# Griffin and mLSTM layer, MLP stage: operand forms loaded straight into their buffers, three of them stored as two parts; squaring shared by two engines; residual rows taken in late

## The chip, the cores and the metric

The kernel runs on one core of a Trainium2 chip. The metric is the device time of one execution in microseconds (us). Engines: PE is TensorE (matmuls), DVE is VectorE, ACT is ScalarE, POOL is GpSimd, SP is SyncE, which only issues DMAs. An engine's name with q (ACTq, SPq) is its instruction queue issuing a DMA.

## The reference

One step of a one-layer hybrid encoder over 1024 prompt columns and 64 sample columns (with a gap of 4: COLS = 1092). The first two thirds of the time are the input projection, an RG-LRU branch, an mLSTM branch and their merge. The change lies in the channel mixer that follows:

```python
x = x + mix @ w_out
hmlp = jax.nn.relu(rmsnorm(x, norm_mlp) @ w_up)      # 1024 -> 4096
x = x + (hmlp * hmlp) @ w_down                       # 4096 -> 1024
y = rmsnorm(x, norm_final)
```

## The kernel before

All data are float32. A product of float32 accuracy is made of three matmul passes: each operand is split into a high part (a copy that rounds to the type fp32r, made on ACT) and a low part (value minus high part, made by a subtraction on DVE for activations and on POOL for weights), and hi*hi, lo*hi and hi*lo are summed in PSUM.

The mixer's two matrix products use seven products of half-size blocks instead of eight (a Strassen-Winograd scheme). The columns are cut into two halves of HALF = 548 columns. B11, B12, B21, B22 are the four quarters of an activation (row half by column half), and the **forms** are B11, B21, B22 and the combinations T1 to T4 (T4 takes B21 in). A form is [128, 4, 548]: four blocks of 128 rows, each as a high and a low part. Products P1 to P7 multiply one weight form by one activation form; the order on PE within a **unit** is P5 (T1), P6 (T2), P2 (B21), P7 (T3), P1 of the next unit (B11), P3 (B22), P4 (T4), each of 24 matmuls. Four units r = 0 to 3 are a **group**. Groups 0, 1, 2, 3 are the up projection (the forms of x stay in SBUF); groups 4, 5, 6 are down products whose operands are the squared hidden activations of up groups 0, 1, 2. The fourth down group's product is the **last projection**: a plain product (L1131) with the whole operand last_x, followed by the final norm.

Each engine runs its own instruction list in order, and semaphores couple them. What matters here:

- PE (`unit`, L1048): P7 waits until DVE has emptied P4 of the unit before; P1 (in the last unit, which has no P1, P3) waits for the two **partials**; P4 waits for the quarter of P2.
- DVE, each unit: `partials` (L2238: P6 plus the copied P1 into snap2, then P5 plus that into snap4, which lies in the tile small), then four output quarters as P2, P7, P3, P4 finish. In groups 0 to 3 each quarter is squared through `relu2` (max with 0 times itself), and in groups 0 to 2 three combinations T1, T2, T4 are formed by four additions or subtractions. In groups 4 to 6 `mixed` multiplies each quarter by the norm's factor (tmp row 3) and adds it to acc, into which the residual x2 was loaded beforehand.
- ACT, each unit: seven high parts of weight forms (`w_form`), the copy of P1 out of PSUM (`copy1`), and in one place (step 3) the two DMAs of `store`, which write the seven forms of the unit before, unsplit, to DRAM (hid_forms). ACT's list has numbered steps: step 0 follows the high part for P7, 1 for P1, 2 for P3, 3 for P4, 4 for the next P5, then come `copy1` and the next P6, step 5, the next P2, and step 6. `w_form` of a product waits for the product four places ahead of it.
- POOL, each unit: four weight combinations and seven low parts of weights; 14 to 16 of the 21.3 us of a unit. At the end it splits the 16 weight chunks of the last projection (L781, L784).
- From one group to the next, in r = 3 of the old and r = 0 of the new, the activation forms are exchanged. SP loads each stored form in two halves (**pieces**) into one of three staging buffers (`stage`), ACT copies the piece to form_hi (`staged_hi`), DVE subtracts into form_lo (`staged_lo`), and the staging buffer is then free for the piece three further on. DVE has these at the following places:

```python
if r == 3 and step == 0:          # ahead of partials
    if v <= DOWN_GROUPS:
        staged_lo(v, T1)
        staged_lo(v, T2)
...
if r == 0 and step == 0 and v > 1:
    staged_lo(v - 1, T4)
```

For the last projection the rows of last_x go the same way (`last_pieces`, `last_hi`, `last_lo`). In the first unit of group 0 DVE also builds T3, B22 and T4 of x from acc.

## Time and profile before

| | |
|---|---|
| time, median of 3 runs | 2244.81 us (2244.59 to 2246.16) |
| time of the profiled execution | 2246.67 us |
| its span in the profile | 2244.9 us |
| mixer, first matmul to last matmul of group 6 | 1477.6 to 2130.8 us |
| last projection | 2130.9 to 2236.1 us, then 8.8 us of final norm and store |

The span is from the first to the last instruction, and the execution has 1.8 us around it. A time in a row is from the start of the span.

### The profile page before, as it was taken

How to read it: one execution, taken by the hardware profiler on the slowest of the kernel's cores; microseconds unless marked ns; L12 is line 12 of the kernel's file. 1: busy time of each engine (PE TensorE's matmuls, PEld its weight loads, DVE VectorE, ACT ScalarE, POOL GpSimd, SP SyncE). 2: the span in 40 equal slices, each digit the busy share in tenths (PEclk: the TensorE clock that was granted, in tenths of full speed). 3: DMA queues.
4: the chain of work that ended last, by engine and by line, in shares of the span. 5: the costliest groups of instructions: out<-in, count | busy, mean ns of one | idle time of the engine just before them, and what ended most of it. 6: DMA issues, size and time to landing. Idle time of an engine off the chain costs nothing.

```text
span 2244.9 us, 37278 instructions
## 1 busy us (share of the span) xinstructions
PE 2160.8 (96%) x14230; PEld 2130.5 (95%) x14230; DVE 1524.6 (68%) x1578; ACT 667.2 (30%) x850; POOL 1144.8 (51%) x783
## 2 busy tenths in 40 slices
PE   7999999999999999999999998989999999898998
PEld 6999999999999999999999998979999999898988
DVE  6576767165757667676757546477777578989866
ACT  4443434113223232323232212232222242433322
POOL 4556555342434334243434243458777768787660
PEclk9999999999999999999999998999999999999999
DMA  3212113431211111121212124423434564433312
GB/s 123 67 58 67 57 57 103 148 95 43 76 55 52 60 47 60 47 64 43 67 45 74 37 84 131 129 80 123 153 128 144 181 199 166 148 105 126 113 61 81
DMA packets 88577, 207.53 MB, mean 92 GB/s; under 512 B 8848, under 2 KB 14096, under 8 KB 87472
## 3 DMA queue, kind: packets, MB, share of 16 engines
q1 hardware_dynamic: 62960, 132.58, 19.2%
q10 hardware_dynamic: 25536, 73.83, 9.7%
q8 instruction: 56, 0.92, 0.2%
q14 instruction: 25, 0.20, 0.0%
HBM read 157.03 MB, written 49.34 MB: 92 GB/s over the span
## 4 chain that ended last, share of the span: by engine, by line
PE 75%; DVE 13%; issue 5%; ACT 3%; DMA 2%; POOL 2%; DVEq 0%; SPq 0%; ACTq 0%; POOLq 0%
PE ps L809 42%; PE ps L1032 21%; PE ps L1131 3%; DVE vt L1709 2%; PE ps L930 2%; DVE acc L1712 2%; DVE form_lo L1712 2%; PE ps L958 1%; DVE tmp L1712 1%; PE ps L976 1%; PE ps L979 1%; DVE snap L1712 1%; ACT vt L1141 1%; DVE xm_lo L1712 1%; PE ps L984 1%
## 5 line engine op out<-in xcount | busy, mean ns | idle before, releaser
L687 POOL TENSOR_TENSOR w_hi<-w_raw,ones 128x512 fp32r<-128x512 f32 x218 | 264.9, 1215 | 837.3 <-PE ps L809 809.1
L809 PE MATMUL ps<-u_hi,w_hi 128*128 128x364 f32 x1560 | 348.1, 331 | 17.1 <-POOL w_lo L690 9.6
L690 POOL TENSOR_TENSOR w_lo<-w_raw,w_hi 128x512 fp32r<-128x512 f32 x218 | 348.3, 1598 | 17.1
L809 PE MATMUL ps<-u_hi,w_lo 128*128 128x364 f32 x1560 | 344.8, 329 | 0.0
L809 PE MATMUL ps<-u_lo,w_hi 128*128 128x364 f32 x1560 | 344.3, 329 | 0.0
L809 PEld LDWEIGHTS ps<-u_hi,w_hi 128*128 128x128 f32 x1560 | 271.0, 189 | 19.6 <-issue 10.6
L809 PEld LDWEIGHTS ps<-u_lo,w_hi 128*128 128x128 f32 x1560 | 271.7, 188 | 0.0
L809 PEld LDWEIGHTS ps<-u_hi,w_lo 128*128 128x128 f32 x1560 | 271.6, 188 | 0.0
L1032 PE MATMUL ps<-form_hi,hi 128*128 128x274 f32 x784 | 169.8, 299 | 27.2 <-DVE small L1712 17.0
L1032 PE MATMUL ps<-form_hi,w_hi 128*128 128x274 f32 x776 | 163.9, 292 | 6.9 <-DVE small L1712 6.5
L1032 PE MATMUL ps<-form_hi,lo 128*128 128x274 f32 x784 | 168.0, 297 | 0.0
L1032 PE MATMUL ps<-form_lo,hi 128*128 128x274 f32 x784 | 167.9, 296 | 0.0
L1032 PE MATMUL ps<-form_hi,w_lo 128*128 128x274 f32 x776 | 162.6, 291 | 0.0
L1032 PE MATMUL ps<-form_lo,w_hi 128*128 128x274 f32 x776 | 162.4, 291 | 0.0
L1032 PEld LDWEIGHTS ps<-form_hi,hi 128*128 128x128 f32 x784 | 130.0, 198 | 28.8 <-DVE small L1712 17.9
L1032 PEld LDWEIGHTS ps<-form_hi,w_hi 128*128 128x128 f32 x776 | 123.6, 190 | 8.5 <-DVE small L1712 7.2
L1032 PEld LDWEIGHTS ps<-form_lo,hi 128*128 128x128 f32 x784 | 129.0, 197 | 0.0
L1032 PEld LDWEIGHTS ps<-form_hi,lo 128*128 128x128 f32 x784 | 128.7, 196 | 0.0
L1032 PEld LDWEIGHTS ps<-form_hi,w_lo 128*128 128x128 f32 x776 | 123.9, 191 | 0.0
L1032 PEld LDWEIGHTS ps<-form_lo,w_hi 128*128 128x128 f32 x776 | 123.4, 190 | 0.0
L1709 DVE SCALAR_TENSOR_TENSOR acc<-acc 128x548 f32<-128x548 f32 (+1 forms) x72 | 99.6, 1383 | 10.8 <-ACT acc L1141 9.5
L1712 DVE TENSOR_TENSOR acc<-ps,acc 128x1092 f32<-128x1092 f32 x64 | 82.4, 1287 | 35.3 <-PE ps L809 35.3
(286 smaller groups left out, 4511.6 us busy)
## 6 DMA issues: line engine op xcount, KB each, us to landing
w_raw<-in_w SPq DMA_DIRECT2D x290, 256.0 KB, 2.6
stage<-hid_forms SPq DMA_DIRECT2D x42, 548.0 KB, 4.0
rstd<-in_w SPq DMA_DIRECT2D x42, 256.0 KB, 2.7
hid_forms<-acc ACTq DMA_DIRECT2D x12, 822.0 KB, 6.6
bc<-out_rows ACTq DMA_DIRECT2D x8, 1092.0 KB, 6.1
hid_forms<-stage ACTq DMA_DIRECT2D x6, 1096.0 KB, 4.4
hid_forms<-acc ACTq DMA_DIRECT2D x6, 1096.0 KB, 4.4
acc<-in_x_t SPq DMA_DIRECT2D x8, 546.0 KB, 8.3
```

Source lines behind the costliest of these rows:

```text
L687: nc.gpsimd.tensor_tensor(w_hi[:, c, :], w_raw[:, c, :], one, ALU.mult).then_inc(s_whi, 1)
L690: nc.gpsimd.tensor_tensor(w_lo[:, c, :], w_raw[:, c, :], w_hi[:, c, :].bitcast(F32), ALU.subtract).then_inc(s_wlo, 1)
L809: mm = nc.tensor.matmul(slots[slot][:, t, :], w, r(k)[:, t * TW:(t + 1) * TW], start=(k == 0 and n == 0), stop=(k == last_k and n == 2))
L930: mm = nc.tensor.matmul(out, l, r, start=(cb == 0 and n == 0), stop=(cb == 1 and n == 2))
L958: nc.tensor.matmul(ps[:, c % 2, 0:VW], kt[:, c % 2, :], vt3[:, c, :], start=True, stop=True).then_inc(m_u_mm, 1)
L976: nc.tensor.matmul(out, vt3[:, c, j * P:(j + 1) * P], sw[:, c % 2, 0:n], start=True, stop=state is None)
L979: nc.tensor.matmul(out, state[:, j * P:(j + 1) * P], bc[:, 1, t0:t0 + n], start=False, stop=True)
L984: nc.tensor.matmul(ps[:, 3 + c % 2, 2 * P:2 * P + n], ones[:], (zw if c else sw)[:, c % 2, 0:n], start=True, stop=True).then_inc(m_o_mm, 1)
L1032: mm = nc.tensor.matmul(out[:, t, :], l, x[:, k, t * HT:(t + 1) * HT], start=(k == 0 and n == 0), stop=(k == 3 and n == 2))
L1131: mm = nc.tensor.matmul(out, l, x, start=(k == 0 and m == 0), stop=(k == KB - 1 and m == 2))
L1709: V.scalar_tensor_tensor(out, in0, scalar, in1, op0, op1).then_inc(inc, 1)
L1712: V.tensor_tensor(out, in0, in1, op).then_inc(inc, 1)
```

## The change

1. Each form is loaded whole (1.12 MB) by a DMA that ACT issues, straight into the form's own buffers, with no staging. B11, B21, T3 and B22 (RAW) are loaded unsplit into the low buffer, then ACT copies the high part and DVE subtracts in place. T1, T2 and T4 (SPLIT) were stored as two parts, and both are loaded: two DMAs, no work on ACT or DVE. Each load waits for the product that used the buffer last.
2. For that the up units make the parts: ACT a high part of each of the three combinations (`sum_hi`, steps 1, 2, 3 of the next unit), DVE three subtractions (`sums_lo`). `store` moves from step 3 to step 6 and writes ten quarters in four DMAs instead of seven in two.
3. Two of four quarters (of P2 and P7) are squared on ACT, by Relu and then Square; DVE keeps the other two.
4. DVE's list: partials come ahead of the operands' low parts; P4's quarter and the last combination of a unit are taken at the start of the next unit.
5. Groups 4 to 6: group 4 writes quarters straight into acc (`direct`), groups 5 and 6 add to it, with no multiplication. Then `row(n)` (new, on DVE) multiplies each whole row of 1092 columns by the norm's factor and adds the residual, which SP loads row by row: rows 0 and 1 after unit r = 1 of group 6, rows 2 and 3 after r = 2, rows 4 to 7 within the first tile of the last projection.
6. last_x is loaded in four pairs of rows by ACT; DVE's `last_lo` pairs stand behind partials and between the quarters of the last unit.
7. First unit of group 0: the order of small operations on ACT and DVE is new (T4's combinations alternate with its low parts; `copy1` stands after seven other ACT operations; one norm sum comes later).

The diff, cut to its core (`form_counts`, sizes and the semaphores' bookkeeping are left out):

```diff
-ADDS = 8
+ADDS = 4
 QUARTERS = 7
+RAW, SPLIT = (B11, B21, T3, B22), (T1, T2, T4)
...
+STORED_HI = 3
+KEPT = FORMS + 3
+UNIT_STORES = 64
...
-    hid_q = [quarters(stage[:].rearrange("p a c -> p (a c)"), 0, 4), quarters(acc_flat, 3, 4)]
-    hid_t = [quarters(acc_flat, 0, 3), quarters(acc_flat, 7, 3)]
+    hid_q = [quarters(stage[:].rearrange("p a c -> p (a c)"), 0, 4), quarters(acc_flat, 5, 4)]
+    hid_t = [quarters(acc_flat, 0, 3), quarters(acc_flat, 9, 3)]
+    hid_h = [(quarters(acc_flat, 3 + 9 * j, 2), quarters(stage[:].rearrange("p a c -> p (a c)"), 4 + j, 1))
+             for j in range(2)]
...
+        def row(n):
+            if n < 2:
+                for j in range(2):
+                    sp.wait_ge(h_st[j], FORMS_STORED)
+                sp.wait_ge(o_st, 16 * KB)
             else:
-                sp.wait_ge(s_nlo, n - STAGES - 2 * FORMS * DOWN_GROUPS + (LO_LAST + 1))
-            return stage[:, s, :], h_in[s]
-        def pieces(v, first, end):
-            for n in range(first, end):
-                f, half = n // 2, n % 2
-                dst, inc = stage_free(piece(v, f, half))
-                src = forms_d[FORMS * (v - 1) + STORED[f], :, 2 * half:2 * half + 2, :]
-                sp.dma_start(dst, src.rearrange("p j c -> p (j c)")).then_inc(inc, 16)
-        def last_pieces(first, end):
-            for n in range(first, end):
-                dst, inc = stage_free(piece(DOWN_GROUPS + 1, 0, 0) + n)
-                sp.dma_start(dst[:, 0:COLS], hid_d[n]).then_inc(inc, 16)
-        def residual(first):
-            sp.dma_start(acc[:, first:first + 4, :], x2_d[first:first + 4].rearrange("j p c -> p j c"))\
-                .then_inc(g_in[first // 4], 16)
+                sp.wait_ge(f_row, 2 * (n - 2) + 2)
+            sp.dma_start(stage[:, n % 2, 0:COLS], x2_d[n]).then_inc(g_in[n % 2], 16)
...
-                    pieces(v, 0, 3)
-                elif r == 0 and v > 1:
-                    pieces(v - 1, 3, 5)
-                elif r == 1 and v > 1:
-                    pieces(v - 1, 13, 14)
                 late21_12(group, r)
-                if r == 0 and v > 1:
-                    pieces(v - 1, 5, 13)
...
+                if group == ALL_GROUPS - 1 and r in (1, 3):
+                    row(r - 1)
+                    row(r)
         for c in range(2 * KB):
+            if c in (2, 3, 10, 12):
+                row({2: 4, 3: 5, 10: 6, 12: 7}[c])
...
+        def upper_half(j):
+            a(t4_f[:, j, :], acc[:, j, SECOND], ACT.Copy, o_e, scale=gain2(j))
         scaled_half(KB - 1)
         half_hi(B21, 3, acc[:, KB - 1, FIRST], KB - 1)
+        upper_half(0)
         combined_hi(KB - 1)
         act.wait_ge(w_add, 3)
         a(w_his[2], wsum[:], ACT.Copy, v_hi)
+        for j in range(1, 4):
+            upper_half(j)
+        square(KB - 1)
+        act.wait_ge(r_raw12, 16)
+        a(w_his[3], raw12, ACT.Copy, v_hi)
         act.wait_ge(s_mm, 1)
...
+            act.wait_ge(h_step, FORMS * (4 * group + r) + 7)
+            th, t_hi2 = hid_h[r % 2]
+            for src, first, n in ((hid_q[r % 2], 0, 4), (hid_t[r % 2], 4, 3), (th, 7, 2), (t_hi2, 9, 1)):
+                dst = forms_d[bass.ds(KEPT * group + first, n)][:, :, r, :]
                 act.dma_start(dst.rearrange("f p c -> p f c"), src).then_inc(h_st[r % 2], 16)
...
+        def relu2(group, r, i):
+            u, ap = 4 * group + r, hid_out(group, r)[(0, 3)[i]]
+            act.wait_ge(s_q, QUARTERS * u + (3, 4)[i])
+            a(ap, ap, ACT.Relu, h_sq)
+            act.wait_ge(h_sq, 4 * u + 2 * i + 1)
+            a(ap, ap, ACT.Square, h_sq)
+        def sum_hi(group, r, i):
+            u, (th, t_hi2) = 4 * group + r, hid_h[r % 2]
+            if i == 0:
+                for stored_hid, count in hid_free(group, r):
+                    act.wait_ge(stored_hid, count)
+            act.wait_ge(h_step, FORMS * u + (1, 3, 4)[i])
+            a((th[:, i, :] if i < 2 else t_hi2[:, 0, :]).bitcast(F32R), hid_t[r % 2][:, i, :], ACT.Copy, h_hi)
+        def load_raw(v, i):
+            f = RAW[i]
+            if i == 0:
+                for j in range(2):
+                    act.wait_ge(h_st[j], 2 * UNIT_STORES * v)
+            act.dma_start(form[f][1][:].bitcast(F32), forms_d[KEPT * (v - 1) + STORED[f]])\
+                .then_inc(raw_in(v, i)[0], 16)
+        def load_split(v, f):
+            done, count = split_in(v, f)
+            if count > 32:
+                act.wait_ge(done, count - 32)
+            for part in range(2):
+                src = forms_d[KEPT * (v - 1) + STORED[f] + (0 if part else STORED_HI)]
+                act.dma_start(form[f][part][:].bitcast(F32), src).then_inc(done, 16)
...
+        def raw_hi(v, i):
+            done, count = raw_in(v, i)
+            act.wait_ge(done, count)
             for half in range(2):
-                n = piece(v, f, half)
-                act.wait_ge(h_in[n % STAGES], 16 * (n // STAGES) + 16)
-                a(form[f][0][:, 2 * half:2 * half + 2, :].rearrange("p j c -> p (j c)"), stage[:, n % STAGES, :],
-                  ACT.Copy, s_nhi)
-        def last_hi(first):
-            for b in range(first, first + 2):
-                n = piece(DOWN_GROUPS + 1, 0, 0) + b
-                act.wait_ge(h_in[n % STAGES], 16 * (n // STAGES) + 16)
-                a(last_x[:, b, 0, :], stage[:, n % STAGES, 0:COLS], ACT.Copy, s_nhi)
+                hi, lo = (form[RAW[i]][part][:, 2 * half:2 * half + 2, :] for part in range(2))
+                a(hi, lo.bitcast(F32), ACT.Copy, s_nhi)
...
+                if step in late_sums[0:3]:
+                    for i in range(3):
+                        if late_sums[i] == step:
+                            sum_hi(*prev, i)
+                if step == 4:
+                    relu2(group, r, 0)
+                    relu2(group, r, 1)
+                elif step == 5 and isinstance(group, int) and group == 0 and r in (1, 2):
+                    norm_out(r)
+                elif step == 6:
+                    store(*prev)
...
+                if (r, step) == (2, 5):
+                    load_raw(v, 0)
+                elif (r, step) == (3, 1):
+                    raw_hi(v, 0)
+                    act.wait_ge(s_mm, index(group, r, P5) + 1)
+                    load_split(v, T1)
+                elif (r, step) == (3, 2):
+                    act.wait_ge(s_mm, index(group, r, P6) + 1)
+                    load_split(v, T2)
+                elif (r, step) == (3, 3):
+                    act.wait_ge(s_mm, index(group, r, P2) + 1)
+                    load_raw(v, 1)
+                elif (r, step) == (3, 4):
+                    act.wait_ge(s_mm, index(group, r, P7) + 1)
+                    load_raw(v, 2)
+                elif (r, step) == (3, 6):
+                    raw_hi(v, 1)
+                    act.wait_ge(s_mm, index(group, r, P3) + 1)
+                    load_raw(v, 3)
...
+            if (r, step) == (0, 0) and v > 1:
+                raw_hi(v - 1, 2)
+            if (r, step) == (0, 1) and v > 1:
+                raw_hi(v - 1, 3)
+                act.wait_ge(s_mm, index(group, r, P5))
+                load_split(v - 1, T4)
...
+        def sums_lo(group, r):
+            u, t, (th, t_hi2) = 4 * group + r, hid_t[r % 2], hid_h[r % 2]
+            dve.wait_ge(h_step, FORMS * u + 4)
+            for i in range(3):
+                dve.wait_ge(h_hi, 3 * u + i + 1)
+                hid_combine(t[:, i, :].bitcast(F32R), t[:, i, :], th[:, i, :] if i < 2 else t_hi2[:, 0, :],
+                            ALU.subtract)
+        def up_unit(group, r, prev, extra=None):
+            q = hid_out(group, r)
             extra = extra if extra is not None else (lambda step: None)
+            hid21(*prev)
+            last_sum(*prev)
+            dve.wait_ge(s_q, QUARTERS * (4 * group + r))
             partials(group, r)
+            sums_lo(*prev)
             for stored_hid, count in hid_free(group, r):
                 dve.wait_ge(stored_hid, count)
-            hid11(group, r, q[0])
+            quarter(group, r, P2, q[0], snap1[:], 2)
             extra(0)
-            hid22(group, r, q[3])
+            quarter(group, r, P7, q[3], snap4, 2)
+            quarter(group, r, P7, snap2[:], snap2[:], 1)
             extra(1)
-            hid12(group, r, q[1])
-            if isinstance(group, int) and u == 0:
-                dve.wait_ge(o_st, 16 * KB)
-            dve.wait_ge(h_step, 8 * u + 3)
-            hid_combine(t[:, 0, :], q[1], q[0], ALU.subtract)
-            dve.wait_ge(h_step, 8 * u + 4)
-            hid_combine(q[1], q[3], q[1], ALU.subtract)
-            dve.wait_ge(h_step, 8 * u + 5)
-            hid_combine(t[:, 1, :], q[1], q[0], ALU.add)
-            hid21(group, r, q[2])
-            dve.wait_ge(h_step, 8 * u + 7)
-            hid_combine(t[:, 2, :], q[2], t[:, 1, :], ALU.subtract)
+            hid12(group, r)
+            hid_sums(group, r)
...
-            if r == 3 and step == 0:
-                if v <= DOWN_GROUPS:
-                    staged_lo(v, T1)
-                    staged_lo(v, T2)
...
+                f = {(3, 1): B11, (3, 4): B21, (3, 5): T3}.get((r, step))
+                if f is not None:
+                    raw_lo(v, f)
+            else:
+                i = {(3, 1): 0, (3, 2): 1, (3, 3): 2, (3, 4): 3}.get((r, step))
+                if i is not None:
+                    last_lo(i)
+            if v > 1 and (r, step) == (0, 1):
+                raw_lo(v - 1, B22)
...
+        def direct(group, r, product, n, half, part, count, over):
+            mm_done(group, r, product)
+            dve.wait_ge(s_q, QUARTERS * (4 * group + r) + max(count, over))
+            tt(as2(acc[:, n, (FIRST, SECOND)[half]]), bank(group, r, product), as2(part), ALU.add, s_q)
...
-            tt(part, part, tmp[:, 3, (FIRST, SECOND)[half]], ALU.mult, h_add)
...
+        def row(n):
+            dve.wait_ge(g_in[n % 2], 128 + 16 * (n // 2) + 16)
+            tt(acc[:, n, :], acc[:, n, :], tmp[:, 3, :], ALU.mult, f_row)
+            dve.wait_ge(f_row, 2 * n + 1)
+            tt(acc[:, n, :], acc[:, n, :], stage[:, n % 2, 0:COLS], ALU.add, f_row)
...
+        for group in range(UP_GROUPS + 1, ALL_GROUPS):
             for r in range(4):
                 u, part1, part2 = 4 * group + r, snap1[:], snap2[:]
-                if group == UP_GROUPS and r % 2 == 0:
-                    dve.wait_ge(g_in[r // 2], 144)
-                operands(group, r, 0)
+                dve.wait_ge(s_q, QUARTERS * u)
                 partials(group, r)
+                operands(group, r, 1)
                 quarter(group, r, P2, part1, part1, 2)
                 mixed(u, part1, 0, 2 * r, 3, 1)
-                operands(group, r, 1)
+                operands(group, r, 2)
                 quarter(group, r, P7, part1, snap4, 2)
                 quarter(group, r, P7, part2, part2, 1)
-                mixed(u, part1, 1, 2 * r + 1, 4, 3)
-                operands(group, r, 2)
+                mixed(u, part1, 1, 2 * r + 1, 4, 2)
+                operands(group, r, 3)
                 quarter(group, r, P3, snap4, snap4, 2)
-                mixed(u, snap4, 1, 2 * r, 6, 5)
-                operands(group, r, 3)
+                mixed(u, snap4, 1, 2 * r, 6, 3)
+                operands(group, r, 4)
                 quarter(group, r, P4, part2, part2, 5)
-                mixed(u, part2, 0, 2 * r + 1, 7, 7)
+                mixed(u, part2, 0, 2 * r + 1, 7, 4)
+                operands(group, r, 5)
+                if group == ALL_GROUPS - 1 and r in (1, 2):
+                    row(2 * r - 2)
+                    row(2 * r - 1)
...
+                if t == 0 and n < 4:
+                    row(4 + n)
```

## Rows read from the trace of the kernel before

**Rows 1.** Part 1 of the page: busy time of each engine over the span.

```profile
PE 2160.8 (96%) x14230; PEld 2130.5 (95%) x14230; DVE 1524.6 (68%) x1578; ACT 667.2 (30%) x850; POOL 1144.8 (51%) x783
```

**Rows 2.** Busy time by stretch: stretch, length, each engine's busy (x instructions), clock, DMA.

```profile
1477.60:1525.00 47.40, 36.41 (x238) 35.04 (x237) 43.49 (x44) 21.11 (x34) 26.47 (x18) 0.86 0.14 46
1700.00:1750.00 50.00, 50.00 (x395) 50.00 (x393) 36.52 (x37) 11.37 (x18) 38.46 (x27) 1.00 0.44 151
1833.00:1860.00 27.00, 23.18 (x165) 22.96 (x164) 24.65 (x22) 14.53 (x18) 15.43 (x10) 0.87 0.74 247
1926.00:1945.00 19.00, 14.54 (x99) 14.54 (x100) 18.44 (x18) 10.27 (x12) 12.67 (x8) 0.82 0.66 203
1953.00:1970.00 17.00, 13.99 (x110) 13.77 (x109) 16.48 (x16) 4.10 (x8) 14.76 (x10) 1.00 0.11 32
2021.00:2040.00 19.00, 14.45 (x99) 14.23 (x98) 18.35 (x18) 9.52 (x12) 12.49 (x7) 0.82 0.63 197
2049.00:2066.00 17.00, 13.94 (x98) 13.72 (x97) 16.45 (x16) 3.38 (x6) 14.94 (x10) 0.90 0.10 32
2118.00:2131.00 13.00, 8.57 (x55) 8.13 (x54) 11.43 (x12) 5.35 (x6) 8.22 (x5) 0.87 0.47 153
1890.00:1895.00 5.00, 5.00 (x42) 5.00 (x41) 4.83 (x6) 1.45 (x3) 4.62 (x3) 1.00 0.97 380
```

**Rows 3.** Waits of PE from 1800 to 2131: total us, times, longest.

```profile
PE ps L1032 <- DVE small L1712: 23.1, 6, 4.5
```

**Rows 4.** DVE's timeline at the first exchange of forms: start, length.

```profile
1832.19 1.97 DVE L1712 TENSOR_TENSOR form_lo<-stage,form_hi 128x1096 fp32r<-128x1096 f32 x1 [2.17 <-ACT form_hi L1141]
1834.77 1.30 DVE L1712 TENSOR_TENSOR form_lo<-stage,form_hi 128x1096 fp32r<-128x1096 f32 x1 [0.61 <-ACT form_hi L1141]
1835.99 0.72 DVE L1712 TENSOR_TENSOR snap<-ps,snap 128x548 f32<-128x548 f32 x1
1836.82 0.73 DVE L1712 TENSOR_TENSOR small<-ps,snap 128x548 f32<-128x548 f32 x1
```

**Rows 5.** Groups on DVE from 1525 to 2130: shapes, count, busy us, mean ns, idle before.

```profile
L1712 DVE TENSOR_TENSOR form_lo<-stage,form_hi 128x1096 fp32r<-128x1096 f32 x42 | 77.3, 1874 | 4.9 <-ACT form_hi L1141 4.3
L1712 DVE TENSOR_TENSOR snap<-ps,snap 128x548 f32<-128x548 f32 x76 | 54.8, 722 | 28.0 <-PE ps L1032 26.8 <-DVE tmp L2314 0.3
L1709 DVE SCALAR_TENSOR_TENSOR acc<-acc 128x548 f32<-128x548 f32 x40 | 52.4, 1309 | 1.0
L1712 DVE TENSOR_TENSOR acc<-acc 128x548 f32<-128x548 f32 x24 | 32.1, 1338 | 0.8
```

**Rows 6.** One tile's instructions: duration in ns, shortest, median, longest.

```profile
L1712 DVE TENSOR_TENSOR form_lo<-stage,form_hi x42: 1287/2274/2398, 1821.1 to 2048.8; 128x1096 fp32r<-128x1096 f32 x42
L1709 DVE SCALAR_TENSOR_TENSOR stage<-stage x24: 711/1344/1832, 1499.4 to 1740.3; 128x548 f32<-128x548 f32 x24
L1141 ACT ACTIVATE form_hi<-stage x42: 1097/1118/1127, 1819.1 to 2046.8; 128x1096 fp32r<-128x1096 f32 x42
```

**Rows 7.** DMA issues: KB each, median us from issue to landing.

```profile
stage<-hid_forms SPq DMA_DIRECT2D x42, 548.0 KB, 4.0
hid_forms<-acc ACTq DMA_DIRECT2D x12, 822.0 KB, 6.6
```

**Rows 8.** Groups on ACT and on POOL from 1525 to 2130, as rows 5.

```profile
L1141 ACT ACTIVATE snap<-ps 128x548 f32<-128x548 f32 x26 | 16.3, 628 | 81.9 <-DVE acc L1712 49.8 <-PE ps L1032 32.0
L704 POOL TENSOR_TENSOR lo<-wsum,hi 128x512 fp32r<-128x512 f32 x40 | 58.3, 1458 | 39.2 <-ACT hi L1141 39.0
```

**Rows 9.** Timelines of PE and ACT in the first unit of group 0.

```profile
1484.54 0.63 ACT L1141 ACTIVATE snap<-ps 128x548 f32<-128x548 f32 x1 [0.41 <-DVE form_lo L1712]
1486.37 0.49 PE L1032 MATMUL ps<-form_hi,hi 128*128 128x274 f32 x2 [2.27 <-issue]
1514.85 0.80 PE L1032 MATMUL ps<-form_hi,hi 128*128 128x274 f32 x2 [6.09 <-DVE form_lo L1712]
1519.53 0.41 PE L1032 MATMUL ps<-form_hi,w_hi 128*128 128x274 f32 x2
```

**Rows 10.** Timelines of DVE and POOL around the start of the last projection.

```profile
2125.21 4.32 DVE L1712 TENSOR_TENSOR last_x<-stage,last_x 128x1092 fp32r<-128x1092 f32 x2
2134.12 1.70 POOL L784 TENSOR_TENSOR last_w<-w_raw,last_w 128x512 fp32r<-128x512 f32 x1
```

More of the change, by code:

```diff
@@ L1672, in late @@
+                last_hid(group, r, step)
+                operands(group, r, step)
             return between
@@ L2311, in recip @@
+        first_unit()
         def recip(step):
@@ L2387, in mixer_add, with mixed @@
+        def mixed(u, part, half, n, count, done):
+            dve.wait_ge(s_q, QUARTERS * u + count)
             if half:
```

337 lines of the change are left out of this document (175 added, 162 removed).

## The prediction

> **What bounds the kernel now.** I read the busy times of the page first: PE is at 96% [rows 1], so only time in which PE stands or is slow can be won. The table by stretch then shows where that is. In the up groups nothing is lost: 395 matmuls in 50 us, 0.1266 us each [rows 2]. A stretch with x matmuls loses its length minus 0.1266x; that counts waits and the slower matmuls behind them, where the granted clock has fallen from 2.4 towards 1.2 GHz (the mean is 0.82 to 0.90 in most of these stretches) [rows 2]:
>
> - start of group 0: 47.4 - 238 x 0.1266 = 17.3
> - into group 4: 27 - 165 x 0.1266 = 6.1
> - into group 5: 6.5 + 3.1 = 9.6
> - into group 6: 6.5 + 4.6 = 11.1
> - last unit of group 6: 13 - 55 x 0.1266 = 6.0
>
> The exchanges of forms thus cost 26.8 us, the last unit 6.0. The waits of PE name one releaser for six of them, the second partial, 23.1 us [rows 3]. DVE's timeline says why it is late: subtractions of pieces stand ahead of the two partials, which themselves take 0.72 and 0.73 [rows 4].
>
> **The up units (items 2, 3).** T0 is the start of a unit's P5; a product takes 24 x 0.1266 = 3.04 us and a unit 21.3. DVE has seven operations that read PSUM (0.72), before also four squares (1.31) and four sums (1.34) [rows 5]: 15.7 us; the trace has 36.52 in 50, or 15.6 in 21.3 [rows 2]. After, two squares and seven sums or differences: 5.0 + 2.6 + 9.4 = 17.0. The latest duty is the partials, wanted at T0+12.2. From the end of P3 of the unit before (T0-3.0) the list is one quarter, a square, three sums, a quarter, a square, a sum, two partials: 0.7 + 1.3 + 4.0 + 0.7 + 1.3 + 1.3 + 1.4 = 10.7, done at T0+7.7: 4.5 us of cover. ACT makes the last of the three high parts behind the high part for P4, at T0+10.4, and the rest of DVE's list ends near 14. ACT gains seven operations at 0.63 [rows 8], 4.4 us, on 11.37 in 50, so 4.9 in 21.3 [rows 2]. Behind the squares wait the next P5's successors, `copy1` and the high part for P6: about T0+16.6, and it is due, with 1.5 of POOL behind it [rows 8], at T0+24.3. The store grows from 1.96 to 2.8 MB; at 380 GB/s [rows 2] plus a landing of some us [rows 7] it is over in about 10 us, and its buffers are wanted 11 us after the issue, with slack behind that. I cost the up groups at 0. If all sums and squares take what the longest of their kind do (1.8, [rows 6]), DVE has 5.0 + 9 x 1.8 = 21.2 us, just a unit.
>
> The Trainium skill, "ScalarE: Activation LUTs", section "Rules for kernel authors", speaks against item 3: relu belongs on VectorE. Here two passes on ACT at 0.63 make 1.3, as much as the 1.31 of one DVE operation, so by that rule nothing is gained by speed and the sum stays at 0, for the moved work runs on the engine that is a quarter busy.
>
> **Exchanges into groups 4, 5, 6 (items 1, 4).** Removed on DVE ahead of the partials: T1, T2 and T4, six subtractions at 1.87 each [rows 5]. The partials now follow P6 directly, at T0+7.6 in the unit r = 3, against 12.2 wanted, so the six waits of [rows 3] go. What is late next are the loads. Ten times 1.12 MB instead of seven: at 380 GB/s, the rate of a stretch with the DMA engines 0.97 busy [rows 2], a load takes 3.0 us, and about five weight loads add 0.7 each. Issued on ACT: B11 at T0-5, T1 at T0+5, T2 at 6.2, B21 at 9.2, T3 at 15. In line they land near 12.5, 19.2, 22.9 and 26.6 (T1, T2, B21, T3). T1 is due at 21.3 and T2 at 24.3: hidden. B21 is due at 27.4: two high halves at 1.12 [rows 6] and two subtractions at 1.87 give 25.9 and 27.8, just hidden. T3 is due at 30.4: behind B21, P4's quarter and an addition DVE ends its halves at 31.7 and 33.6, PE waits 1.3 and then 0.4. B22 (due 38) and T4 (issued 31, landed 38.7, due 41) just fit. With 1.87 this is 1.7 us an exchange; with the median 2.27 [rows 6] 3.5; with loads at 300 GB/s about 5; with 1.29 nothing. I take 2.5, which leans to the median: 7.5 for three, and 26.8 - 7.5 = 19.3 us won. The ends: 27 and 8. ACT blocks at step 6 until B21 has landed, and behind it stand the next high parts for P7 and P1, with 5 and 5 us of cover.
>
> **Last unit and last projection (items 5, 6).** Removed: 48 multiplications in groups 4 to 6, which DVE had time for. Added: 16 operations on 1092 columns, which I price as the subtraction of 1096: 1.87, bounds 1.29 and 2.40 [rows 6]. Their place counts. Rows 2 and 3 are taken in behind P4's quarter of unit r = 2, so in the last unit from T0+2.2 to T0+9.8, and the partials end at 11.3, still ahead of P3 at 12.2. Then last_lo pairs (3.7 each) alternate with the quarters. From T0+9 POOL splits weight chunks without a pause, and there such subtractions took 4.32 for two [rows 10], so I use 2.2: the first pair ends at 15.7, P2's quarter at 16.4 (P4 wants it at 15.2), the second pair near 22, P7's quarters near 23.7, and the last projection may not start before these: it was due at 18.2 plus 1.2, so PE waits 4.3. Blocks 6 and 7 come behind a third pair and P3's quarter: the last pair ends near 36. PE ends the first output block near 37 instead of 24: 13 us lost where 6.0 were. Bounds: at 1.29 throughout 1.5 lost, at 2.4 about 15. POOL gets its first chunks earlier than before, since SP no longer has the pieces ahead of them: 0.9 us of small waits go. Net: +6. Rows 4 to 7 add 15 us to DVE in the first tile; four PSUM banks of 5.8 us of matmuls each cover the delay: 0.
>
> **Start of group 0 (item 7).** `copy1`, which P6 waits for, comes behind three scalings, a square and a weight copy: its end goes from 1485.1 to about 1488.4, and P6 starts 2.0 later than at 1486.37 [rows 9]. But DVE reaches B22 and T4 sooner: my list ends T4's last low part at 1512.4, so P4 ends near 1513.8 instead of 1519.5 [rows 9]. ACT then has the two squares' first half ahead of the next P5's high part, and P5 starts near 1515, P6 waits about 1 more: net -3.5, between 0 and -6.
>
> **Sum.** -3.5 - 19.3 + 6 = -16.8 us. The profiled execution would be 2246.67 - 16.8 = 2229.9, and the median of runs, 1.9 below that execution, 2244.81 - 16.8 = 2228.0.
>
> **The rivals.**
> A. The last unit's pile dissolves: POOL's pauses leave DVE at 1.3 to 1.6 there and the rows cost nothing, exchanges near 0. For: 1.29 occurs [rows 6]. Against: [rows 10]. Gain 24 to 31, 2214 to 2221. Chance 0.17.
> B. The loads are the new bound: ten loads in one line and ACT blocked behind them leave 5 to 8 us at each exchange. For: DMA is at 0.74 and 247 GB/s in the first exchange already [rows 2]. Against: those pieces waited for three buffers. Gain 3 to 9, 2236 to 2242. Chance 0.17.
> C. Slower: DVE becomes the bound of the up units. It decides from the point at which DVE's list exceeds 21.3 us; with 21.2 when everything takes 1.8 (above) it needs something more, such as the wait for the third high part. At 2.0 us over in eleven units it is +22, and with the gains elsewhere about 2250. For: 0.71 to 1.83 for one operation [rows 6]. Against: 4.5 us of cover. The Trainium skill, "SBUF — State Buffer", has VectorE operations with two SBUF inputs and GpSimd shut each other out for a whole instruction; by that rule each of nine may wait for one POOL operation, which is this case. Chance 0.10.
>
> **How the numbers follow.** The forecast, gain 10 to 23 (2222 to 2235), has 0.54, A 0.17, B 0.17, C 0.10, and 0.02 lies elsewhere. The range 2214 to 2242 takes in A and B. A measurement of this kernel tells 0.2% (4.5 us) from no change: faster 0.82 (all of the forecast, A, two thirds of B), same 0.07, slower 0.11.
>
> **What would show it.** Right: no wait for the partials into groups 4 to 6; a wait of 1 to 4 us at P7, released by form_lo of T3 or by ACT's wait for a load; a stretch of 8 us or more lost around the start of the last projection, released by quarters and by last_x; up units with PE at 395 matmuls in 50 us. Wrong: less than 395 there (C); waits for T1, T2 or T4 loads (B); a last unit as before (A).

## The result, and where the 7 us came from

| | after | before, same chip and call |
|---|---|---|
| median | 2238.81 us (2235.5 to 2241.31, 7 runs) | 2246.16 us (2243.35 to 2249.76, 7 runs) |
| ratio | 0.997, 95% interval 0.996 to 0.9979 | |
| span in the profile | 2235.4 us | 2244.9 us (the execution of 2246.67 us) |

The change makes the kernel faster by 7.4 us. The forecast was 16.8, more than twice that; 2238.8 lies inside the range, among the numbers of rival B. In all the runs below one execution, of e6, took 7892.11 us, and no ratio counts it.

To see where the time went I cut both spans at the same work. A product is 24 matmuls, and all 4704 of the mixer's products are in every trace, so counting them along PE gives the start of each unit's P5. Units are numbered 0 to 27; the exchanges lie at 15 to 16, 19 to 20 and 23 to 24. The last cut is the first matmul of the final norm's column sums.

| stretch, us | before | after | forecast | measured |
|---|---|---|---|---|
| first matmul to unit 1 | 41.7 | 41.5 | -3.5 to unit 2 | -0.2 |
| unit 1 to 2 | 23.1 | 27.4 | | +4.3 |
| 2 to 14, up units | 257.3 | 257.4 | 0 | +0.1 |
| 14 to 18, exchange into group 4 | 92.2 | 94.5 | -3.6 | +2.3 |
| 18 to 22, into group 5 | 95.6 | 85.8 | -7.1 | -9.8 |
| 22 to 27, into group 6 | 118.6 | 108.6 | -8.6 | -10.0 |
| 27 to the first column sums | 79.5 | 84.5 | +6 | +5.0 |
| to the end | 59.1 | 59.3 | 0 | +0.2 |

The mixer and what follows go from 767.1 to 759.0 us, so 8.1 of the 9.5 us between the spans; the other 1.4 is the unchanged stage ahead, which ends anywhere between 1474.0 and 1478.6 us in the traces of this study. The exchange forecast by group is the 26.8 - 7.5 us of the prediction, 2.5 left in each. Two places carry the miss: the start (7.6 us off) and the first exchange (5.9 off). The other exchanges and the last projection together were 5.1 us better than forecast.

The busy times answer to [rows 1]:

```profile
PE 2158.3 (97%) x14230; PEld 2127.3 (95%) x14230; DVE 1450.4 (65%) x1516; ACT 707.3 (32%) x932; POOL 1130.2 (51%) x783
```

The table by stretch (length, busy time of each engine and its instructions, granted clock, DMA share, GB/s) answers to [rows 2]:

```profile
1476.20:1523.60 47.40, 36.21 (x230) 34.58 (x229) 41.38 (x42) 23.18 (x38) 23.47 (x16) 0.86 0.14 46
1700.00:1750.00 50.00, 50.00 (x394) 50.00 (x393) 40.46 (x40) 20.64 (x35) 37.42 (x26) 1.00 0.52 175
1833.00:1860.00 27.00, 22.43 (x172) 21.81 (x170) 14.40 (x12) 13.39 (x18) 16.28 (x11) 1.00 0.90 333
1860.00:1865.00 5.00, 4.27 (x18) 4.28 (x19) 4.86 (x6) 0.64 (x1) 4.59 (x4) 0.50 1.03 371
1926.00:1945.00 19.00, 19.00 (x151) 19.00 (x150) 10.09 (x10) 6.79 (x9) 14.30 (x10) 1.00 0.98 392
2010.00:2029.00 19.00, 19.00 (x151) 19.00 (x150) 12.49 (x12) 6.30 (x10) 14.54 (x9) 1.00 0.97 383
2115.00:2130.00 15.00, 11.19 (x30) 7.73 (x29) 14.50 (x12) 0.00 (x0) 14.69 (x9) 0.66 0.26 70
```

The up units have 394 matmuls in 50 us, as before, with DVE at 40.5 of 50 (17.2 in 21.3; the forecast said 17.0). The 19 us of exchanges 2 and 3 that held 99 matmuls in [rows 2] now hold 151, which is PE without a gap, while the DMA engines are 0.97 and 0.98 busy. The first exchange is another matter: 18 matmuls in the 5 us from 1860, at a granted clock of 0.50.

The waits of PE from the first matmul to 2135 (releaser: us in total, times, longest) take the place of [rows 3]:

```profile
PE ps L1019 <- DVE form_lo L1793: 6.0, 4, 2.5
PE ps L1019 <- ACT snap L1132: 4.0, 1, 4.0
PE ps L1122 <- DVE last_x L1793: 3.8, 3, 2.8
PE ps L1122 <- DVE snap L1793: 3.3, 1, 3.3
PE ps L1019 <- POOL w_lo L689: 3.1, 3, 2.4
PE ps L1019 <- DVE acc L1793: 3.1, 1, 3.1
PE ps L1028 <- DVE acc L1793: 2.6, 1, 2.6
PE ps L1019 <- DMA form_lo<-hid_forms: 1.4, 2, 1.1
PE ps L1019 <- DVE snap L1793: 0.8, 1, 0.8
```

The six waits for the second partial (in the tile small) are gone. Of the 28 us here all but 1.1 (in the third exchange) lie in three places: the start, the first exchange and the last projection.

**The start.** This is the chain of DVE, SP, ACT and PE in the first unit (start, length; the idle time before and its releaser in brackets):

```profile
1493.29 1.28 DVE L1793 TENSOR_TENSOR tmp<-tmp 128x1092 f32<-128x1092 f32 x1
1494.60 0.33 SPq L561 DMA_DIRECT2D raw<-in_w  x1
1497.96 0.63 ACT L1132 ACTIVATE w_hi<-w_raw 128x512 fp32r<-128x512 f32 x1 [8.52 <-DMA w_raw<-in_w]
1499.27 1.26 DVE L1790 SCALAR_TENSOR_TENSOR form_lo<-acc,small,form_hi 128x548 fp32r<-128x548 f32 x1 [3.10 <-ACT form_hi L1132]
1500.08 0.50 PE L1019 MATMUL ps<-form_hi,w_hi 128*128 128x274 f32 x2 [2.35 <-POOL w_lo L689]
```

The first row is the norm sum that item 7 puts later. SP waits for it before it loads a weight for P4 and, next in its list, the weight of P1 (`raw11`); it issues them 0.03 us after the sum. ACT stands 8.5 us for that load, B22's high parts stand behind it in ACT's list, DVE stands 3.1 for those, and PE 2.35 at P1. In unit 1 there is a second wait, in DVE's and PE's timelines:

```profile
1529.92 0.73 DVE L1793 TENSOR_TENSOR acc<-acc 128x548 fp32r<-128x548 f32 x1 [2.33 <-ACT acc L1132]
1533.05 1.84 DVE L1793 TENSOR_TENSOR acc<-acc 128x548 fp32r<-128x548 f32 x1 [2.39 <-ACT acc L1132]
1536.52 0.71 DVE L1793 TENSOR_TENSOR acc<-ps,snap 128x548 f32<-128x548 f32 x1
1537.28 1.13 PE L1028 MATMUL ps<-tmp,ones 128*128 128x512 f32 x2 [2.61 <-DVE acc L1793]
```

Unit 1 alone has its high parts of the sums at steps 3, 4 and 4 of ACT's list, not 1, 2 and 3. DVE waits twice for them, P2's quarter comes at 1536.52, and the mean square's matmuls, which reuse the PSUM it empties, stand 2.6 us.

**The first exchange.** ACT's, DVE's and PE's timelines:

```profile
1830.57 0.38 ACTq L1550 DMA_DIRECT2D hid<-acc  x1
1833.57 0.34 ACTq L1575 DMA_DIRECT2D form_lo<-hid_forms  x1
1851.77 1.12 ACT L1132 ACTIVATE form_hi<-form_lo 128x1096 fp32r<-128x1096 f32 x1 [8.36 <-DMA form_lo<-hid_forms]
1852.91 2.51 DVE L1793 TENSOR_TENSOR form_lo<-form_lo,form_hi 128x1096 fp32r<-128x1096 f32 x2 [7.56 <-ACT form_hi L1132]
1855.58 4.46 DVE L1793 TENSOR_TENSOR form_lo<-form_lo,form_hi 128x1096 fp32r<-128x1096 f32 x2 [0.15 <-ACT form_hi L1132]
1859.96 0.72 DVE L1793 TENSOR_TENSOR acc<-ps,snap 128x548 f32<-128x548 f32 x1
1860.73 0.82 PE L1019 MATMUL ps<-form_hi,w_hi 128*128 128x274 f32 x2 [3.06 <-DVE acc L1793]
```

B21's load, issued at 1833.57, is there at about 1851.7, 18.2 us later. A store of hidden rows (hid, for the last projection) stands in the same line, between T1's and T2's loads; the other exchanges have none. In the second exchange ACT takes up B21 12.8 us after its issue:

```profile
1928.09 0.33 ACTq L1575 DMA_DIRECT2D form_lo<-hid_forms  x1
1940.92 1.12 ACT L1132 ACTIVATE form_hi<-form_lo 128x1096 fp32r<-128x1096 f32 x1 [3.00 <-DMA form_lo<-hid_forms]
```

Behind the late B21 DVE makes four low parts in a row, and only then P4's quarter of unit 15 (1859.96), which P7 waits 3.06 us for. The waits 0.28, 1.96 and 3.06 make 5.3 us; the stretch lost 8.7 (94.5 less four units of 21.45), and the rest is the clock that fell behind them: 0.50 in the row above, and 0.81 in the next 5 us.

**The last projection.** The two long waits, both as forecast behind pairs of last_x's low parts (last_lo) of 4.1 to 4.3 us, after the four operations of rows 2 and 3:

```profile
2094.48 1.29 DVE L1793 TENSOR_TENSOR acc<-acc,tmp 128x1092 f32<-128x1092 f32 x1
2099.44 2.27 DVE L1793 TENSOR_TENSOR acc<-acc,stage 128x1092 f32<-128x1092 f32 x1
2108.94 4.29 DVE L1793 TENSOR_TENSOR last_x<-last_x 128x1092 fp32r<-128x1092 f32 x2
2114.56 0.72 PE L1122 MATMUL ps<-last_x,w_hi 128*128 128x512 f32 x2 [3.35 <-DVE snap L1793]
2124.22 1.22 PE L1122 MATMUL ps<-last_x,w_hi 128*128 128x512 f32 x2 [2.78 <-DVE last_x L1793]
```

### The profile page after: what moved, and what is told of

Same layout as the page of the kernel before. It is cut to its first block, busy times and chain, and to the rows that moved or that the text cites. A ratio compares the mean times of both kernels' runs of the same rounds, so it can differ in the third digit from the quotient of the medians.

```text
span 2235.4 us, 37437 instructions
## 1 busy us (share of the span) xinstructions
PE 2158.3 (97%) x14230; PEld 2127.3 (95%) x14230; DVE 1450.4 (65%) x1516; ACT 707.3 (32%) x932; POOL 1130.2 (51%) x783
## 4 chain that ended last, share of the span: by engine, by line
PE 78%; DVE 10%; issue 5%; ACT 3%; DMA 3%; POOL 1%; DVEq 0%; ACTq 0%; SPq 0%; POOLq 0%
PE ps L795 43%; PE ps L1019 23%; PE ps L1122 4%; DVE vt L1790 2%; PE ps L916 2%; DMA form_lo<-hid_forms 2%; DVE acc L1793 2%; PE ps L944 1%; DVE tmp L1793 1%; PE ps L962 1%; PE ps L965 1%; ACT vt L1132 1%; DVE xm_lo L1793 1%; PE ps L970 1%; DVE act_lo L1793 1%
## 5 line engine op out<-in xcount | busy, mean ns | idle before, releaser
L1793 DVE TENSOR_TENSOR acc<-acc 128x1092 f32<-128x1092 f32 (+2 forms) x72 | 108.5, 1518 | 39.1 <-ACT acc L1176 25.6
```

Source lines behind the costliest of these rows:

```text
L1793: V.tensor_tensor(out, in0, in1, op).then_inc(inc, 1)
```

## The experiments

Eleven runs were made, of ten kernels (e8 and e11 are the same). The same cuts for all of them (us; "mixer on" is everything from the first mixer matmul to the end):

| kernel | to unit 1 | 1 to 2 | 2 to 14 | 14 to 18 | 18 to 22 | 22 to 27 | 27 to sums | mixer on | median | ratio |
|---|---|---|---|---|---|---|---|---|---|---|
| before | 41.7 | 23.1 | 257.3 | 92.2 | 95.6 | 118.6 | 79.5 | 767.1 | | |
| after | 41.5 | 27.4 | 257.4 | 94.5 | 85.8 | 108.6 | 84.5 | 759.0 | 2238.81 | 0.997 |
| e1 | 39.0 | 28.8 | 257.4 | 90.6 | 85.7 | 108.7 | 85.3 | 754.4 | 2231.27 | 0.9945 |
| e2 | 41.4 | 27.4 | 257.4 | 87.4 | 86.0 | 108.8 | 84.8 | 752.0 | 2229.33 | 0.993 |
| e3 | 41.5 | 27.3 | 257.4 | 93.5 | 85.7 | 109.6 | 82.1 | 756.0 | 2234.44 | 0.9956 |
| e4 | 41.9 | 30.6 | 258.9 | 91.9 | 85.7 | 109.4 | 85.0 | 762.3 | 2238.29 | 0.9976 |
| e5 | 41.6 | 29.0 | 257.4 | 96.6 | 90.9 | 113.2 | 85.1 | 773.4 | 2247.58 | 1.0006 |
| e6 | 42.6 | 23.2 | 257.3 | 93.2 | 96.5 | 118.9 | 79.4 | 770.2 | 2249.94 | 1.0022 |
| e7 | 39.1 | 24.6 | 257.4 | 90.8 | 85.7 | 108.9 | 85.4 | 751.0 | 2229.82 | 0.9941 |
| e8 | 39.1 | 24.6 | 257.4 | 85.7 | 85.7 | 107.1 | 82.1 | 740.8 | 2221.25 | 0.99 |
| e9 | 39.1 | 25.4 | 257.4 | 85.7 | 86.1 | 107.9 | 82.2 | 742.7 | 2222.43 | 0.9903 |
| e10 | 39.5 | 26.0 | 258.9 | 88.3 | 86.7 | 108.9 | 82.2 | 749.7 | 2225.37 | 0.9912 |
| e11 | 39.1 | 24.6 | 257.4 | 88.3 | 85.7 | 109.0 | 82.1 | 745.1 | 2221.34 | 0.9893 |

Ratios are to the kernel before in the same call; its median was 2244.1 us for e1 to e4, 2245.19 for e5 to e8, 2245.59 for e9 to e11.

**e1: the weight of P1 is loaded ahead of the wait for the norm sum.** One edit on the changed kernel, in SP's list for unit 1.

```diff
-            if start and r < 2:
-                sp.wait_ge(*((s_ssum, 2 * KB - 1) if r else (s_nlo, 2 * KB)))
+            if start and r == 1:
+                sp.wait_ge(w_add, 4 * u - 1)
+                raw(raw11, first, r_raw11)
+                sp.wait_ge(s_ssum, 2 * KB - 1)
+                raw(raw22s[1], second + 1, r_raw22[1])
+                return
+            if start and r < 2:
+                sp.wait_ge(s_nlo, 2 * KB)
```

> The changed kernel with one edit: in the second unit of group 0 SP issues the load of the weight block raw11 first and only then waits for the last norm sum (which the load of raw22 alone needs). Theory: the change moved that sum on DVE from before T3 to behind it, SP's list stood behind it, and ACT stood 8.5 us for raw11 with B22's high parts queued behind it; then the start of group 0 (first matmul of the mixer to the start of unit 2) falls from 69.1 us to 61 to 64 and the kernel gains 5 to 8 us on the changed one. Rival, that the late copy of P1 and the DVE list decide: the start stays within 1.5 us of 69.1 and the time is the same.

Measured: 2231.27 us, 0.9945 (0.9927 to 0.9963). ACT's high part for P1 has no wait any more:

```profile
1487.93 0.62 ACT L1138 ACTIVATE w_hi<-w_raw 128x512 fp32r<-128x512 f32 x1
```

Unit 1 starts 39.0 us after the first matmul instead of 41.5: the chain through SP cost 2.5 us, and without it the first unit is 2.7 shorter than before. But to unit 2 it is 67.8 us, not the 61 to 64 expected of this run: the wait at the mean square is still there (2.62), and behind it PE runs at about half speed, which it did not in the changed kernel's trace. The 4 us from 1534 in e1, then the 4 us as far behind the wait in the changed kernel (only PE: busy, clock, DMA):

```profile
1534.00:1538.00 4.00, 4.00 (x14) 0.57 0.24 66
```

```profile
1538.00:1542.00 4.00, 4.00 (x26) 1.00 0.23 66
```

Most of the run's gain (3.9 of 4.6 us in its trace) came up elsewhere, in the first exchange, where this kernel waits 4.4 us instead of 5.3 and the clock stays at 1.00. So the time agrees with the theory and the stretches correct it.

**e7: the high parts of unit 0's sums at steps 1, 2, 3 as well.** On top of e1.

```diff
-            unit(0, r, hid(0, r, (0, r - 1), (3, 4, 4) if r == 1 else (1, 2, 3)))
+            unit(0, r, hid(0, r, (0, r - 1)))
```

> On top of the kernel that orders raw11 first: ScalarE rounds the high parts of the first unit's sums after steps 1, 2 and 3 of unit 1, as in every other unit, not after 3, 4 and 4. In the two traces VectorE stands 2.4 us twice for these high parts and TensorE 2.6 us at the mean square behind them, and in the raw11 kernel its granted clock is 0.57 for 4 us after that wait. Theory: unit 1 to unit 2 falls from 28.8 us to 23-25 us, mean square on time, 2226 to 2229 us. Rival: ScalarE is late anyway, since the sums' stores or the weight copies ahead of them hold it: the wait moves to a weight (w_hi of ScalarE) and the time stays at 2230 to 2232 us.

Measured: 2229.82 us, 0.9941 (0.9924 to 0.9959). The mean square runs without a wait, and the clock stays at 1.00 behind it:

```profile
1530.80 1.02 PE L1034 MATMUL ps<-tmp,ones 128*128 128x512 f32 x2
```

Unit 1 to 2 is 24.6 us instead of 28.8, within the 23 to 25 of the theory. The medians, 1.5 us apart, don't separate by themselves; the stretch does (4.2 us).

**e2: the store of hid leaves the line of the first exchange's loads.** One edit on the changed kernel.

```diff
-                if step == 2:
-                    store_last(prev[1])
+                if step == 2 and prev[1] < 2:
+                    store_last(prev[1])
+                elif step == 2 and prev[1] == 3:
+                    store_last(2)
+                    store_last(3)
```

> The changed kernel with one edit: the store of the hidden rows of unit r = 2 of group 3 is issued one unit later, together with that of r = 3, so it no longer lies between the loads of T1 and T2. Theory: the exchange into group 4 loses time because this 1.12 MB lies in the same line ahead of B21, whose landing holds ACT and POOL; units 14 to 17 then take 66 to 70 us instead of 73.3, gain 3 to 7 us. Rival, that the loads alone are too slow there: 72 to 73, no gain.

Measured: 2229.33 us, 0.993 (0.9911 to 0.9946). B21, issued at 1833.18, is taken up at 1846.91, after 13.7 us instead of 18.2:

```profile
1846.91 1.12 ACT L1132 ACTIVATE form_hi<-form_lo 128x1096 fp32r<-128x1096 f32 x1 [3.90 <-DMA form_lo<-hid_forms]
1855.90 0.52 PE L1019 MATMUL ps<-form_hi,w_hi 128*128 128x274 f32 x2 [1.39 <-DVE acc L1796]
```

One wait of 1.39 us is left of 5.3, the clock stays at 1.00, and the stretch shrinks from 94.5 to 87.4 us. The store in the line cost 4.5 us of landing and 7 us on PE.

**e5 and e6: order or direct loads?** Exchanges 2 and 3 won 20 us. e5 keeps the direct loads and puts a pair of low parts ahead of the partials again; e6 is the kernel before with the new order alone. e5 is not quite the old order: ahead of the partials the kernel before had the pieces of T1, T2 and T4, which need no work on DVE any more (and two pairs of last_x in the last unit). e5 has B11's, B22's and last_x's first pair there, which the kernel before took behind the quarters.

```diff
 e5, on the changed kernel, groups 3 to 6
+                operands(group, r, 1)
                 partials(group, r)
-                operands(group, r, 1)
...
 e6, on the kernel before, groups 3 to 6
-                operands(group, r, 0)
                 partials(group, r)
+                operands(group, r, 0)
```

> From unit 12 on (group 3 and all behind it), VectorE takes the low parts of loaded operands ahead of the unit's two partials, as the kernel before does; the direct loads, split stores and everything else of the changed kernel stay. Two edits can have made exchanges 2 and 3 ten us shorter each: the loads straight into the operand buffers, or the partials in front of the low parts. If the order carries it, each of exchanges 2 and 3 loses 3 to 8 us again (units 18 to 21 from 64.1 to 67-72 us, units 22 to 25 from 65.8 to 69-74), each partial waits for a B11 or B22 pair behind it, and the kernel takes 2247 to 2260 us. If the direct loads carry it (fewer staged copies and no wait for a stage), the exchanges stay within 2 us of the changed kernel's and it takes 2237 to 2242 us.

> The kernel before, with one edit: VectorE's two partials stand ahead of the staged low parts at step 0 from unit 12 on. The converse of the run on the changed kernel. If the order carries the gain at the exchanges, most of the 26.8 us that the three exchanges lose comes back here too, and the kernel takes 2225 to 2236 us. If the staging carries the loss, the partials are on time but T1, T2 and T4 come later by two partials (1.5 us each unit), TensorE waits for them instead, and the kernel takes 2241 to 2250 us.

Measured: e5 2247.58 us, 1.0006 (0.9991 to 1.002); e6 2249.94 us, 1.0022 (1.0012 to 1.0032). The stretch from unit 18 to 27 holds both exchanges:

| 18 to 27, us | low parts first | partials first |
|---|---|---|
| staged loads | 214.1 (before) | 215.4 (e6) |
| direct loads | 204.1 (e5) | 194.4 (after) |

The order alone brings nothing. With the direct loads in, the stretch is 19.7 us shorter when the partials come first, and 10.0 when a pair stands ahead of them. The row of the direct loads has items 2, 3 and 5 in it too, so 10.0 is not the worth of item 1 by itself; and since e5's order is not the old one, neither is 9.7 the worth of item 4. PE's waits in e5 from 1885 to 2135, then in e6 from 1885 to 2106:

```profile
PE ps L1019 <- DVE small L1793: 10.2, 3, 3.6
```

```profile
PE ps L1032 <- DVE snap L1712: 10.6, 4, 4.9
PE ps L1032 <- POOL w_lo L704: 4.4, 5, 1.7
```

In e5 the partials wait behind one pair each time: B22's in the first unit of groups 5 and 6, last_x's in the last unit; B11's costs nothing. The four low parts here are T3's and B22's:

```profile
1949.43 8.67 DVE L1793 TENSOR_TENSOR form_lo<-form_lo,form_hi 128x1096 fp32r<-128x1096 f32 x4
1959.62 0.52 PE L1019 MATMUL ps<-form_hi,w_hi 128*128 128x274 f32 x2 [3.43 <-DVE small L1793]
```

In e6 the partials are on time, and PE waits for the quarters (snap) and for weights. The quarters of P7 now stand behind 13 us of DVE work (second exchange): the pieces of T1 and T2, P2's quarter with its multiplication and addition, and the pieces of B21. Of these the changed kernel has dropped T1, T2 and the multiplication (items 1 and 5):

```profile
1931.55 1.06 DVE L1712 TENSOR_TENSOR snap<-snap,tmp 128x548 f32<-128x548 f32 x1
```

So item 4 pays only once work has been taken off DVE; no run tells how much of that is item 1 and how much item 5. e5 as a whole is no faster than the kernel before: its 10 us are eaten by 5.8 more than before up to unit 2, 4.4 at the first exchange and 5.6 at the last projection.

**e3: rows 2 and 3 after the last unit.** SP loads the rows behind them later.

```diff
-                if group == ALL_GROUPS - 1 and r in (1, 2):
-                    row(2 * r - 2)
-                    row(2 * r - 1)
+                if group == ALL_GROUPS - 1 and r in (1, 3):
+                    row(r - 1)
+                    row(r)
```

> The changed kernel with rows 2 and 3 taken in by DVE after the last unit instead of before it, and SP's loads of rows 4 to 7 moved to later weight chunks. Theory: 7.2 us of row work stand ahead of the partials, the quarters and last_x's low parts of the last unit and decide when the last projection starts and its first block ends; from the start of the last unit to the last norm matmul it takes 134.9 us and should take 129 to 131, gain 4 to 6 us. Rival, that the order of the last_x pairs and the contention with POOL decide alone: 133 to 135, no gain.

Measured: 2234.44 us, 0.9956 (0.9939 to 0.9972). The wait for P7's quarters before the last projection falls from 3.35 to 0.90 us, and the 0.81 at 2107.87 goes; the waits for last_x are 4.4 in all for 3.8, since the pairs themselves still take 17 us of DVE:

```profile
PE ps L1122 <- DVE last_x L1793: 4.4, 4, 2.1
PE ps L1122 <- DVE snap L1793: 0.9, 1, 0.9
```

The last stretch is 2.4 us shorter, half of what was expected of it (the stretch that the expectation names takes 132.7 us).

**e4 and e10: all four squares back on DVE (item 3 undone)**, first on the changed kernel, later on the one with the four edits (e8).

```diff
-            a(ap, ap, ACT.Relu, h_sq)
-            act.wait_ge(h_sq, 4 * u + 2 * i + 1)
-            a(ap, ap, ACT.Square, h_sq)
+            V.scalar_tensor_tensor(ap, ap, 0.0, ap, ALU.max, ALU.mult).then_inc(h_sq, 2)
```

> The changed kernel with item 3 undone: all four quarters of a unit are squared on DVE, each behind its quarter, none on ACT. Theory (my forecast's step): the up units have cover for it, DVE has 19.6 us of 21.3, and units 2 to 14 take 257.2 us as before, within 1 us; small effects of either sign in the first two units. Rival, that the squares on ACT are what keeps DVE under a unit: 1 us or more for each of 12 units, at least 10 us slower than the changed kernel.

> On the kernel with the four edits: all four squares of an up unit on VectorE (item 3 undone). On the changed kernel this made no difference in the median, but its trace showed 3 us more in unit 1, 1.5 more in the up units (one wait) and 2.6 less at the first exchange. If the sharing is worth nothing where VectorE has its cover (0, as predicted for the up units), the kernel takes 2220 to 2223 us, with the mean square of unit 1 on time. If VectorE is at its limit (seven sums, four squares: 5.0 + 5.2 + 9.4 = 19.6 us of 21.3 with the durations of before), single waits come up in unit 1 and in the up units: 39 + 24.6 to 41 + 27, units 2 to 14 over 258, 2223 to 2228 us.

Measured: e4 2238.29 us, 0.9976 (0.9966 to 0.9986), not to be told from the changed kernel; e10 2225.37 us, 0.9912 (0.9895 to 0.9928), beside 2221.34 for e11 in the same call (0.9893, 0.9877 to 0.991). The intervals overlap, but both traces show 1.5 us more from unit 2 to 14, in unit 4, where the second partial is late (PE's timeline in e10):

```profile
1600.96 0.52 PE L1025 MATMUL ps<-form_hi,w_hi 128*128 128x274 f32 x2 [0.78 <-DVE small L1798]
```

So with items 1 and 2 in, four squares on DVE are just too many in one unit of the twelve. On e8's kernel sharing them is worth some 4 us (4.0 between the medians, 4.6 between the traces, 1.5 of it in the up units). In e4's trace the mixer is 3.3 us longer than in the changed kernel's (3.2 in unit 1, 1.5 in the up units, 2.6 back in the first exchange); in the medians nothing of it is seen.

**e8 and e11: e1, e2, e3 and e7 together.**

> The changed kernel with four edits at once: raw11 in front of the wait for the norm sum, the store of hid moved out of the first exchange's line, the last group's rows after its last unit, high parts of unit 0's sums at steps 1, 2, 3. If the places are independent, the gains by stage add: about 2 (start to unit 1) + 4 (unit 1) + 7 (exchange 1) + 2 to 3 (last unit and projection) = 15 to 16 us of the changed kernel's 2238.8: 2221 to 2225 us. Rival: part of each gain was TensorE's clock, which falls behind waits whose place moves: then the sum is off by up to 4 us either way, 2225 to 2229 us.

> The kernel with the four edits again, to stand beside the other two of this call: 2221 us, 2219 to 2224, by the earlier run.

Measured: e8 2221.25 us (2220.09 to 2224.08), 0.99 (0.9883 to 0.9917); e11 2221.34 us. The four gains add up: the sum of 15 to 16 us foreseen stands at 17.6 (2238.81 - 2221.25, in different calls; 18.2 between the traces). e8's first exchange takes 85.7 us, four units of PE without a gap; in e11 the same kernel waits 2.27 us there. Its B21 takes 14.6 us from issue to use, that of e8 12.9: the load is still just on the edge. This is the best kernel of the study, 1% faster than the one before.

**e9: the copy of P1 early again**, on top of e8.

```diff
         a(w_his[2], wsum[:], ACT.Copy, v_hi)
+        act.wait_ge(s_mm, 1)
+        act.wait_ge(s_nlo, LO_AT[0, T2, 3])
+        copy1(0, pairs[0])
         for j in range(1, 4):
             upper_half(j)
```

> On the kernel with the four edits: in the start of group 0 ScalarE copies P1 out of PSUM right behind the high part for P6, ahead of three scalings, a square and the high part for P2, as the kernel before had it. P6 waits 4.05 us for this copy now and 2.3 us before the change. If the price of its late place is that wait, P6 starts 1.5 to 2.5 us sooner, P5 of unit 1 as much sooner (39.1 to 37-38 us from the first matmul), and the kernel takes 2218 to 2221 us. Rival: the scalings (T4's) or P2's weight are as tight, and P2 or P4 waits what P6 no longer does: no difference, 2221 to 2223 us.

Measured: 2222.43 us, 0.9903 (0.9886 to 0.9919), no difference. P6 starts 8.56 us after the first matmul instead of 10.35, but P1 then stands 2.87 us for the second partial, instead of 0.89:

```profile
1485.77 0.49 PE L1025 MATMUL ps<-form_hi,hi 128*128 128x274 f32 x2 [2.27 <-issue]
1499.28 0.83 PE L1025 MATMUL ps<-form_hi,w_hi 128*128 128x274 f32 x2 [2.87 <-DVE small L1802]
```

The rival held: unit 1 starts 39.1 us after the first matmul in both.

## Why the prediction was half right

- **What bounds it, and the up units at 0: right.** 257.4 us for twelve units against 257.3; DVE at 17.2 us per unit for a computed 17.0. The Trainium skill, "ScalarE: Activation LUTs", section "Rules for kernel authors", has relu on VectorE; I weighed it at 0. The traces speak against it in this place: e4 and e10 put the squares back on VectorE, the fuller engine here, and lose 1.5 us in the up units.
- **Exchanges into groups 5 and 6: right in mechanism, too small in size.** No wait for partials, PE full. The forecast kept 2.5 us each for T3; the loads came in at 383 to 392 GB/s, and PE waited 0 and 1.1 us. -19.8 came of it instead of -15.7. The forecast gave the whole gain to items 1 and 4 together; e6 shows that item 4 alone does nothing. What item 5 adds to item 1 here, with its multiplications off DVE, no run separates.
- **Exchange into group 4: this step failed.** "In line they land near 12.5, 19.2, 22.9 and 26.6" counted ten loads and five weights, and not the store of hid, which the same list issues between T1 and T2. B21 landed at T0+27.6 (T0 is unit 15's start, 1824.1), 4.7 late. Without the store, in e2, it is taken up at T0+23.2, near the forecast's number, and in the second exchange of the changed kernel at T0+22.3. Late B21 pushes T3 and then P4's quarter, and the clock falls behind the waits: +2.3 for a forecast -3.6, and e2 gets 7.1 back by moving that store. This was rival B at one exchange of three. That the time came out among rival B's numbers is luck: B put 5 to 8 us on each exchange, and more than half of the miss came from the start.
- **Start of group 0, "net -3.5": this step failed.** It came out at +4.1. Missing were two waits behind item 7's and item 2's lists: SP's, since the late norm sum stands in front of a weight load (2.5 us, e1), and DVE's for high parts of sums in unit 1 (4.2 us with the slow clock behind it, e7 against e1; 2.8 against the changed kernel's 27.4, where the clock stayed). The forecast noted that one norm sum comes later and followed the lists of ACT and DVE, but not SP's, nor the high parts into unit 1. The two make 5.2 of the 7.6 us. The other 2.4 are the size of the gain itself: with both mended (e7, e8) unit 2 starts 1.1 us sooner than before, not 3.5, and DVE ends T4's last low part 36.6 us after the first matmul (e8), where the forecast's list had it at 34.6. Why that list ran 2 us longer stays open.
- **The late copy of P1: right in size, and free.** P6 started 1.8 us later from the first matmul (10.35 for 8.56), for a forecast 2.0; e9 shows that this costs nothing, as P1 waits for the partial anyway.
- **Last unit and projection, +6: right, +5.0.** The quarter that held the start (3.35 us for a computed 4.3), the pairs at 4.3, the rows on DVE are all as described; e3 confirms that rows 2 and 3 were about 2 us of it.
- **Rival A** did not occur, **rival C** neither: its point, DVE at 21.3 us a unit, was 4 us away. The Trainium skill, "SBUF — State Buffer", section "Who interferes with whom", has a VectorE instruction with two SBUF inputs and a GpSimd one that reads SBUF block each other for a whole instruction. The trace agrees in direction: a pair of low parts takes 2.51 us at 1852.91, with POOL idle until 1854.49, and 4.46 at 1855.58 beside POOL's work. It lengthens single instructions but, with 4 us of cover, not the unit.

The terms add up: the start 7.6 us worse, the first exchange 5.9 worse, exchanges 2 and 3 4.1 better, the last projection 1.0 better, 0.3 worse elsewhere, so 16.8 - 8.7 = 8.1 us, which the two traces show from the first mixer matmul on.

What stays open: why the first exchange is 2 to 4 us shorter in e1, e4 and e7 than in the changed kernel and e3, though none of them touches its loads. B21 takes 17.0 to 17.2 us from issue to use in these and 18.2 and 18.5 in the other two, and the clock falls less; what makes that one microsecond wasn't found.
